# Query and key norms of a two-block transformer: row factors split into two float32r parts and spread over the partitions by a constant selector

**Profiler page.** One profiled execution on the slowest core, in us unless ns is written; L12 is line 12 of the kernel. 1 busy time (PEld: TensorE's weight loads), 2 busy tenths in 40 slices (PEclk: granted clock), 3 DMA queues, 4 the chain that ended last, 5 costly groups with the idle time before them and its releaser, 6 DMA issues. The chain is left out here.

```text
span 3371.6 us, 52216 instructions
## 1 busy us (share of the span) xinstructions
PE 3180.3 (94%) x20854; PEld 2602.3 (77%) x20854; DVE 1503.1 (45%) x2671; ACT 1340.1 (40%) x2452; POOL 1154.5 (34%) x640
## 2 busy tenths in 40 slices
PE   7989999999989999989999999999999988799998
PEld 6857788877667888878787888777888767588787
DVE  4963444118744343131376310267323348833473
ACT  4353333223433333242366313267223237733463
POOL 4531444445314444434201322242234422226202
PEclk9999999999999999989999999999999999899999
DMA  4345222223452222222000111110112200013102
GB/s 148 114 158 187 82 100 94 98 84 120 157 192 77 100 94 97 100 91 88 26 2 18 56 60 63 55 44 15 57 62 88 76 19 1 4 54 103 48 2 76
DMA packets 81815, 262.19 MB, mean 78 GB/s; under 512 B 11936, under 2 KB 13344, under 8 KB 81568
## 3 DMA queue, kind: packets, MB, share of 16 engines
q1 hardware_dynamic: 81568, 258.79, 22.7%
HBM read 239.34 MB, written 2.10 MB: 72 GB/s over the span
## 5 line engine op out<-in xcount | busy, mean ns | idle before, releaser
L175 PE MATMUL ps<-hs,head 128*128 128x512 f32 x4176 | 868.3, 365 | 18.5 <-PEq L95 5.6
L175 PE MATMUL ps<-hs,WS 128*128 128x512 f32 x4176 | 861.3, 364 | 7.6 <-POOL WS L156 7.6
L175 PEld LDWEIGHTS ps<-hs,head 128*128 128x128 f32 x4176 | 713.0, 189 | 167.1 <-issue 19.1
L175 PEld LDWEIGHTS ps<-hs,WS 128*128 128x128 f32 x4176 | 713.3, 189 | 144.2 <-POOL WS L156 9.7
L156 POOL TENSOR_TENSOR WS<-W,WS 128x1024 fp32r<-128x1024 f32 x168 | 406.3, 2418 | 618.0 <-ACT WS L148 618.0
L156 POOL TENSOR_TENSOR head<-W,head 128x1024 fp32r<-128x1024 f32 x165 | 398.3, 2414 | 616.7 <-ACT head L148 616.5
L148 ACT CAST WS<-W 128x1024 fp32r<-128x1024 f32 x168 | 176.2, 1049 | 350.8 <-PE ps L175 324.2
L1630 ACT ACTIVATE prob<-ps,low 128x768 f32<-128x768 f32 (+4 forms) x320 | 223.4, 700 | 181.4 <-DVE low L1702 178.7
L1702 DVE TENSOR_REDUCE low<-ps 128x1 f32<-128x768 f32 (+4 forms) x320 | 216.5, 702 | 94.8 <-PE ps L1145 90.4
L148 ACT CAST head<-W 128x1024 fp32r<-128x1024 f32 x165 | 172.7, 1047 | 198.8 <-PE ps L175 198.6
L1145 PE MATMUL ps<-kk,qq 64*128 64x256 f32 (+3 forms) x2064 | 214.2, 334 | 38.3 <-ACT prob L1362 24.2
(11 more groups left out here) (290 smaller groups left out, 3925.4 us busy)
## 6 DMA issues: line engine op xcount, KB each, us to landing
W<-in_stream_dram SPq DMA_DIRECT2D x432, 512.0 KB, 3.5
swap<-prj SPq DMA_DIRECT2D x168, 64.0 KB, 2.1
band<-in_bias_band_dram SPq DMA_DIRECT2D x8, 512.0 KB, 3.5
prj<-prj SPq DMA_DIRECT2D x64, 64.0 KB, 2.9
xT<-in_x_dram SPq DMA_DIRECT2D x4, 512.0 KB, 8.3
W<-in_stream_dram SPq DMA_DIRECT2D x1, 2048.0 KB, 13.6
xT<-turned SPq DMA_DIRECT2D x8, 256.0 KB, 6.5
out_dram<-xT SPq DMA_DIRECT2D x8, 256.0 KB, 2.7
```

Source lines behind the costliest of these rows:

```text
L175: last = pe.matmul(out, a(i), b(j), start=start and n == 0, stop=stop and n == 2)
```

**Timings so far.**

- time, median of 3 (range): 3384.76 us (3370.6 to 3385.7)
- profiled execution, time / span: 3373.4 us / 3371.6 us
- TensorE busy (matmul): 3180.3 us, 94%
- VectorE, ScalarE, GpSimd busy: 45%, 40%, 34%
- granted TensorE clock, mean: 0.98 of full speed
- spreading (L2311): instructions: 384 on tiles of 32 rows x 64 columns

**Computes.**

```python
def rms_norm_2(x, g):
    xf = x.astype(jnp.float32)
    y = xf * lax.rsqrt(jnp.mean(xf * xf, axis=-1, keepdims=True) + EPS)
    return (y * g.astype(jnp.float32)).astype(x.dtype)
...
    q = rms_norm_2(q.reshape(b, n, A_KV_HEADS, A_GROUP, HEAD_DIM), q_g)
    k = rms_norm_2(k.reshape(b, n, A_KV_HEADS, HEAD_DIM), k_g)
...
    for i in range(DEPTH_2):
        kind, j = i % N_MIXERS, i // N_MIXERS
        ...
        u, z = jnp.split(h @ w_in, [n_mix_cols], axis=-1)
        o, oc = mixer_a(...)   # or mixer_b, mixer_c
        x = x + gt[:, None] * ((o * jax.nn.silu(z)) @ w_out)
```

**Modification.** The row factors are no longer spread as float32 by a broadcast column of the identity, one head (64 columns) at a time. They are split into `row_parts`: a float32r copy and the rest. The front 512 columns are split by GpSimd after its weight split of the gate tile 3, the last 256 by VectorE after both reciprocals. One product then spreads both heads of a tile with a constant 0/1 selector of 32 rows x 128 columns, `M.spreads`, which is loaded and copied to float32r once, between the blocks; two products (one for each part) are summed in PSUM. Two buffers are added in SBUF (`spreads`, 2 KB, and `row_parts`, 6 KB in each partition; `ones_at`, 2 KB, between the blocks alone), and the scratch for dynamic DMAs is set to 1024 bytes.

```diff
-X_COS, X_SIN, X_ROW, X_WIN, X_ALL = np.cumsum([0, S, S, 64, 2 * NEAR]).tolist()
+X_COS, X_SIN, X_ROW, X_WIN, X_SPREAD, X_ALL = np.cumsum([0, S, S, 64, 2 * NEAR, 4 * P]).tolist()
...
+        ones_at = sbuf(nc, mem, "ones_at", [P, 4, P])
...
+                sp.dma_start(ones_at[:].rearrange("p v n -> p (v n)"), const2_dram[:, X_SPREAD:X_ALL]
+                             ).then_inc(ones_loaded, 16)
...
+                pool.wait_ge(ones_loaded, 16)
+                nc.gpsimd.tensor_copy(M.spreads[:], ones_at[:])
...
-    row = lambda t: P // 4 * (t % 4) + 2 * (t // 4)
...
+        row_parts = sbuf(nc, mem, "row_parts", [P, 2, N], F32R)
...
+                if j == z_tile + 3:
+                    pool.wait_ge(inverted, 1)
+                    nc.gpsimd.tensor_copy(row_parts[:, 0, 0:S], rows[:, 0:S]).then_inc(front_high, 1)
+                    pool.wait_ge(front_high, 1)
+                    nc.gpsimd.tensor_tensor(row_parts[:, 1, 0:S], rows[:, 0:S], row_parts[:, 0, 0:S], ALU.subtract
+                                            ).then_inc(rows_split, 1)
...
             def spread_rows(i):
                 if i == 0:
-                    pe.wait_ge(inverted, 1)
+                    pe.wait_ge(rows_split, 2)
                 else:
                     pe.wait_ge(normed, 2 * i)
                 for s, (x, y) in enumerate(segments(N)):
-                    for n, t in enumerate(pairs[i]):
-                        for hd in range(2) if widths[t] > x else ():
-                            r = row(t) + hd
-                            last = pe.matmul(M.ps[64 * hd:64 * hd + 64, 4 + 2 * n + s, 0:y - x],
-                                             M.const[quarter(t), C_ID + r:C_ID + r + 1].broadcast_to([P // 4, 64]),
-                                             rows[quarter(t), x:y], start=True, stop=True)
+                    for part in range(2):
+                        for n, t in enumerate(pairs[i]):
+                            if widths[t] > x:
+                                last = pe.matmul(M.ps[:, 4 + 2 * n + s, 0:y - x], M.spreads[quarter(t), t // 4, :],
+                                                 row_parts[quarter(t), part, x:y], start=part == 0, stop=part == 1)
                 last.then_inc(spread, 1)
...
                 used = P if a == 0 or widths[0] == N else 2 * (z_tile - q_tiles) * 16
-                ins = nc.vector.reciprocal(rows[0:used, a:b], rows[0:used, a:b])
-            ins.then_inc(inverted, 1)
+                nc.vector.reciprocal(rows[0:used, a:b], rows[0:used, a:b]).then_inc(inverted, 1)
+            dve.wait_ge(inverted, 2)
+            nc.vector.tensor_copy(row_parts[0:used, 0, S:N], rows[0:used, S:N]).then_inc(back_high, 1)
+            dve.wait_ge(back_high, 1)
+            nc.vector.tensor_tensor(row_parts[0:used, 1, S:N], rows[0:used, S:N], row_parts[0:used, 0, S:N], ALU.subtract
+                                    ).then_inc(rows_split, 1)
...
+        M.spreads = sbuf(nc, two, "spreads", [P, 4, P], F32R)
...
+    for v in range(4):
+        x[:, X_SPREAD + v * P:X_SPREAD + (v + 1) * P] = i[:, None] % 32 == 2 * v + i // 64
...
-    nc = bacc.Bacc("TRN2", target_bir_lowering=False, num_devices=1)
+    nc = bacc.Bacc("TRN2", target_bir_lowering=False, num_devices=1, dynamic_dma_scratch_size=1024)
```

More of the change, by code:

```diff
@@ L277, in between_blocks @@
         squares, ctx_squares = sbuf(nc, mem, "squares", [P, KD, S]), sbuf(nc, mem, "ctx_squares", [P, KD, CTX])
+        ones_at = sbuf(nc, mem, "ones_at", [P, 4, P])
         with stage(nc, "scaled", "moved", "squared", "paired", "added", "ctx_loaded", "ctx_squared", "ctx_paired",
-                   "pars_loaded", "rooted", "inverted", "vector_step") as (block, sems):
+                   "pars_loaded", "rooted", "inverted", "vector_step", "ones_loaded") as (block, sems):
             (scaled, moved, squared, paired, added, ctx_loaded, ctx_squared, ctx_paired, pars_loaded, rooted, inverted,
-             vector_step) = sems
+             vector_step, ones_loaded) = sems
             @block.sync
@@ L2240, in tiles_projection @@
             "normed", "gate_copied", "even_swapped", "odd_swapped", "cos_part", "sin_part", "turned",
-            "modulated", *FirstRows.SEMS, *MapWeight.SEMS) as (block, sems):
+            "modulated", *FirstRows.SEMS, *MapWeight.SEMS, "front_high", "back_high", "rows_split") as (block, sems):
         WS = M.head, sbuf(nc, mem, "WS", [P, 2, SLOT], F32R)
+        row_parts = sbuf(nc, mem, "row_parts", [P, 2, N], F32R)
         shared = z_tile == 2 * PAIRS2
@@ L2247, in tiles_projection @@
         swapped, (cos_part, sin_part, turned, modulated) = sems[11:13], sems[13:17]
+        front_high, back_high, rows_split = sems[27:30]
         rows_at = z_tile + 6
@@ L2486, in second_block @@
                     k_tile, v_col = (lambda t: PAIRS2 + t), (lambda t: t * P)
-                band = (bias_dram, const2_dram[:, X_WIN:X_ALL]) if kind == 1 else None
+                band = (bias_dram, const2_dram[:, X_WIN:X_SPREAD]) if kind == 1 else None
                 operands_mem = mix.enter_context(ExitStack())
```

**Outcome.** The edit hardly moved the run time (-0.4%).

| | before | after |
|---|---|---|
| time, median of 6 (range) | 3382.7 us (3370.6 to 3385.7) | 3368.0 us (3357.8 to 3374.2) |
| ratio, 95% interval | | 0.996 [0.9943, 0.9976] |
| span of the profiled execution | 3371.6 us | 3356.8 us |

The kernel became 0.4% faster: 14.7 us by the medians, 8 to 19 us by the interval. (In 29 further runs the kernel before had a median of 3379.1 us; against that the gain is 11.1 us.) All instructions of the weight products and of the attention stand in the same order as before.

A forecast was written before the change was run, and what follows sets the result against it. TensorE was taken to set the pace in the second block's query and key projections. Spreads gaining about 15 us, less 2 to 4 us of waits, net about 11, gave 3371 us from a median of 3384.8; range 3356 to 3390.

The forecast's parts named there:

- That TensorE's time there counts one to one: Query and key projection, second block's four layers: TensorE sets the pace, so spread time lost or gained reaches the end fully.
- That two row groups run side by side: New spreads: eight float32r products alternate two row groups and overlap at the score products' ratio 0.65, gaining about 15 us.
- The size of a spread: Each pair's spread on TensorE: 0.83 us instead of 1.45 for 22 pairs, 0.55 instead of 1.01 for four.
- The wait for the split rows: Each layer's first spread waits for both parts, up to 0.8 us, about 1 in the last; 2 to 4 in all.
- the net of about 11 us: Whole kernel: about 15 us gained by the spreads, against 2 to 4 us of waits for the split rows.
- a base that was high by chance: Time before: median 3384.8 us lies at the top of 3370.6 to 3385.7; the profiled execution took 3373.4.
- The strongest way to the other side: Spreads keep 1.45 us, row split delays GpSimd's next weight split 3 us a layer: 3403 us; slower given 0.11.

**Why the prediction was right, and where its terms were off.**

**The main cause.** The kernel is faster because TensorE, which sets the pace in the projections, is held for 22.3 us by the 26 spreads of the row factors instead of 35.9. With the old float32 products put back, and all the rest of the change kept, the gain is gone: 1.001 of the kernel before [0.9997, 1.0024], where the change as made is at 0.996 [0.9943, 0.9976].

**That TensorE's time there counts one to one** was the first step, and held: from the beginning of the second block to the end the profiled execution is 11.1 us shorter, and the parts found in the trace (13.6 less for spreads, 1.3 and 1.6 more for a wait and a lower clock) make 10.7. That the two are so close is luck: with the old products put back, where the parts give 2.9 us more than before, the profiled execution had 7.8. The repeated runs bear the step out more coarsely: 14.7 us less by the medians, 8 to 19 by the interval.

**That two row groups run side by side**, read off the score products of the attention (1.25 us for what one by one would be 1.92), was the step on which the size of the gain hung. It held: with both tiles of a pair in the same quarter of the partitions, and the same instructions in number and size, a full spread took 1.58 us instead of 0.90, longer than the old 1.45, and the kernel was back at 1.0007 of the one before. The Trainium skill, "TensorE: Matmul & The Clock Gate", section "Why this matters for your kernels", says that products of few rows run at the same time when their operands lie in different groups of 32 partitions; these two numbers agree. The old float32 spread profited from the same thing already, and more: its 4 products a segment, two quarters times two halves of the columns, lay in four different tiles, so its 16 passes ran in four rounds of four. The 8 new products also run in four rounds, of two each. What became shorter is the round: from the start of one to the start of the next the old ones took 0.48, 0.43, 0.22 and 0.32 us (in the spread at 1603.32 us of the kernel before), the new ones 0.34, 0.24, 0.12 and 0.21 (at 1599.87 us after). A float32 pass of 512 columns holds its tile for 0.43 us, a float32r product for 0.23. So the gain needs both: products that take half as long, and two row groups that keep the rounds at four.

**The size of a spread** was forecast at 0.83 us and 0.55 in the last layer, by the ratio 0.65 of the score products; it was 0.90 and 0.66. The gain was 13.6 us, not 15. The array time of a full spread with two groups side by side is, as an estimate, 1536 columns at 2.4 GHz, 0.64 us, of a short one 0.43 us (one column a cycle: at 1.2 GHz the trace has 0.43 us for 512 columns); the trace has 0.26 and 0.23 us on top. That remainder hardly shrinks with the work: the score products had 0.29 us over an array time of 0.96. A ratio taken from that longer work made it shrink in proportion; array time and remainder added, 0.64 + 0.29, would have given 0.93.

**The wait for the split rows** was forecast at 2 to 4 us over the four layers, with up to 0.8 us in each. It was 1.3 us: 0.3 in the first layer, nothing in the two layers of 16 tiles, 1.0 more than before in the last, where a tile of 512 columns takes TensorE 5.8 us instead of 8.7 and hides less. The forecast carried the first layer, where the spread followed the reciprocals by 0.8 us, over to all; in a layer of 16 tiles the kernel before had 2.2 us between them (2147.62 to 2149.82 us), room enough for the split. Its own figures for the first layer also gave no more than some 0.2 to 0.4 us past 1603.32 us, not 0.8. GpSimd's copy took 0.61 us, not 1.1, so VectorE's back half came last (1599.82 us against 1599.21).

**What the forecast did not have** is the clock. The stop of 1.45 us in the last layer was followed by a stretch at half speed, 12 weight products in 4.61 us instead of 3.03: 1.6 us. With idle products ahead of that wait the clock stayed at 1.00 and the 12 products took 3.01 (one execution). The slow stretch came in all three kernels that had this stop. By this the last layer lost the 1.99 us that its spreads had gained (4 x 0.36 and 0.55), and 0.6 more. The two misses, a wait smaller and a clock penalty not foreseen, cancel: 2.9 us against the 2 to 4 of the forecast. So the net of about 11 us was met, by 10.7, partly by luck.

**The time.** 3371 us were forecast and 3368.0 measured. The forecast allowed for a base that was high by chance, and the base did come out lower: 3384.8 us in 3 runs, 3382.7 with 3 more, 3379.1 in 29 others. The strongest way to the other side, no overlap and a delay of GpSimd's next weight split by 3 us a layer, did not occur: TensorE waited 18.0 us in all for GpSimd's weight splits (20.2 before). The smaller scratch and the moved buffers, alone in the kernel before, made 1.0001 [0.9989, 1.0014]. The 3.7 us by which the profiled execution after was ahead as the second block began are no more than scatter: five kernels with the same first block reached that point between 1451.0 and 1461.9 us.

**What to carry to other kernels.**

When a small product is swapped for another type or shape, count rounds and not passes: how many products run side by side before and after (row groups, column groups, and the order in which instructions name them), and how long one round takes in either type. A new short step ahead of TensorE costs its wait, and where TensorE stops it can cost the clock behind it too; read the granted clock of the stretch after the stop. Where a wait can't be hidden, a few idle products ahead of it can be worth more than the time they take.

**What the runs showed of the hardware.**

- A stop of 1.45 us in a stage where TensorE was otherwise busy (11.0 of the 11 us from 3099 to 3110 us) was followed by a lower clock: of the 12 products behind it some ran at half the rate, start to start 0.43 us for 512 columns instead of 0.23, which is 1.2 instead of 2.4 GHz. A stop of 0.43 us at the same place in the kernel before, and of 0.3 us in the first layer after, was not followed by it. The stop came again with the same slow stretch when the old products were put back, and when both tiles of a pair lay in one quarter. But stops of 1.82 us in the third layer of the kernel before and of 1.78 and 2.32 us behind the second layer's projection in the kernel after left the clock at 1.00: a stop of this length can cost the clock, and need not. The Trainium skill, "TensorE: Matmul & The Clock Gate", section "What's actually happening", says that the full clock is granted by how busy the engine has lately been; the run with idle products agrees.
- Eight float32r products of 32 rows x 128 columns, 512 and 256 columns wide, take 0.90 us in two row groups and 1.58 us in one, start to next start.
- A float32 pass takes about twice as long as a float32r product of as many columns: 0.43 us against 0.23 for 512, 0.22 against 0.12 for 256, start to start.
- Single executions of the same first block differed by 10.9 us at its end. A difference of 3 or 4 us between two profiles, in a part that a change leaves alone, says nothing of the change.
